# Second attention of a two-block model: the strided branches grouped by residue mod 4

**Profile.** One profiled execution on the slowest core, in us unless ns is written; L12 is line 12 of the kernel. 1 busy time (PEld: TensorE's weight loads), 2 busy tenths in 40 slices (PEclk: granted clock), 3 DMA queues, 4 the chain that ended last, 5 costly groups with the idle time before them and its releaser, 6 DMA issues.

```text
span 3053.9 us, 34662 instructions
## 1 busy us (share of the span) xinstructions
PE 2798.6 (92%) x11710; PEld 1771.9 (58%) x11710; DVE 1928.1 (63%) x5020; ACT 888.7 (29%) x1684; POOL 1189.5 (39%) x838
## 2 busy tenths in 40 slices
PE   9898999977778877799999999999999999999998
PEld 3345444432223322244448777888888877788887
DVE  8956777788888887777765985444032177554411
ACT  4732111111111111121113884222132167522222
POOL 5302333444434433343330334444444433344443
PEclk9999999999999999899999999999999999999999
DMA  3128999999999998999996112223223222122232
GB/s 126 54 89 346 420 420 413 403 421 421 421 421 421 421 422 359 407 420 419 414 414 204 50 53 83 96 96 102 95 86 100 82 84 81 43 96 96 96 104 75
DMA packets 128930, 715.86 MB, mean 234 GB/s; under 512 B 15815, under 2 KB 20583, under 8 KB 62952
## 3 DMA queue, kind: packets, MB, share of 16 engines
q0 software_dynamic: 74352, 543.04, 43.1%
q1 hardware_dynamic: 53368, 168.63, 16.3%
q10 hardware_dynamic: 1072, 2.47, 0.2%
HBM read 711.74 MB, written 2.34 MB: 234 GB/s over the span
## 4 chain that ended last, share of the span: by engine, by line
PE 45%; DMA 21%; issue 14%; DVE 8%; POOL 8%; ACT 3%; another core or an unknown queue 0%; POOLq 0%; SPq 0%; DVEq 0%; ACTq 0%
DMA arena<-in_peer_uv,arena 16%; PE ps L530 15%; PE ps L764 12%; POOL w_lo L408 6%; DMA ring<-in_peer_uv,arena 3%; PE ps L1893 3%; PE ps L1331 2%; PE ps L1345 2%; DVE arena L1048 2%; PE ps L1317 2%; PE ps L795 2%; PE ps L1954 2%; POOL arena L1110 2%; DMA n<-in_peer_uv,arena 1%; PE ps L711 1%
## 5 line engine op out<-in xcount | busy, mean ns | idle before, releaser
L764 PE MATMUL ps<-arena 128*128 128x512 f32 x1792 | 842.0, 615 | 145.9 <-DVE arena L1059 142.4
L1110 POOL DMA_INDIRECT arena<-in_peer_uv,arena x448 | 473.2, 1056 | 796.7 <-PE ps L764 647.1
L764 PEld LDWEIGHTS ps<-arena 128*128 128x128 f32 x1792 | 336.9, 195 | 602.4 <-issue 351.5
L1048 DVE CUSTOM_DVE_ANT_0 arena<-arena,sq 128x1024 f32<-128x1024 f32 x448 | 531.4, 1223 | 242.4 <-DMA arena<-in_peer_uv,arena 237.6
L408 POOL TENSOR_TENSOR w_lo<-ring,w_hi 128x1024 fp32r<-128x1024 f32 (+1 forms) x156 | 416.7, 2671 | 511.4 <-ACT w_hi L421 511.4
L530 PE MATMUL ps<-n_hi,w_hi 128*128 128x512 f32 x992 | 388.4, 392 | 0.7 <-issue 0.4
L530 PE MATMUL ps<-n_hi,w_lo 128*128 128x512 f32 x992 | 388.1, 391 | 0.0
L530 PE MATMUL ps<-n_lo,w_hi 128*128 128x512 f32 x992 | 385.7, 393 | 0.2 <-DVE n_lo L457 0.2
L912 ACT ACTIVATE arena<-arena,tok_scale 128x2 f32<-128x2 f32 x256 | 75.7, 296 | 1051.1 <-DVE arena L1048 1051.1
L421 ACT CAST w_hi<-ring 128x1024 fp32r<-128x1024 f32 (+1 forms) x156 | 173.8, 1114 | 652.0 <-PE ps L530 652.0
L530 PEld LDWEIGHTS ps<-n_hi,w_hi 128*128 128x128 f32 x992 | 186.2, 188 | 44.8 <-issue 2.6
(11 more groups left out here) (314 smaller groups left out, 4096.4 us busy)
## 6 DMA issues: line engine op xcount, KB each, us to landing
ring<-in_a_up SPq DMA_DIRECT2D x44, 512.0 KB
ring<-in_b_up SPq DMA_DIRECT2D x44, 512.0 KB
ring<-in_a_in SPq DMA_DIRECT2D x40, 512.0 KB
ring<-in_w_q SPq DMA_DIRECT2D x32, 512.0 KB
ring<-in_b_q SPq DMA_DIRECT2D x24, 512.0 KB
ring<-in_a_down SPq DMA_DIRECT2D x16, 704.0 KB
ring<-in_b_down SPq DMA_DIRECT2D x16, 704.0 KB
ring<-in_w_in SPq DMA_DIRECT2D x16, 512.0 KB
```

The lines of the kernel that those rows point to most:

```text
L764: mm = pe.matmul(bank(2 * (tt % 2) + q), diag[:, no % DIAGS, r, :], uvrow[p][r][:, D + 512 * q:D + 512 * q + 512], start=slot + r == 0, st ...
L1048: ins = dve.tensor_tensor_reduce(out=u, in0=u, in1=ntok[:, tt, :], scale=1.0, scalar=0.0, op0=ALU.mult, op1=ALU.add, accum_out=dots[:, p, ...
L1110: pool.indirect_dma_start(uvrow[p][r], None, t["peer_uv"], bass.IndirectOffsetOnAxis(ap=expert_id[:, tt, slot + r:slot + r + 1], axis=0)). ...
```

**Old kernel.**

| what | value |
| --- | --- |
| time, median of 3 runs | 3058.39 us (3057.18 to 3060.39) |
| span of the profiled execution | 3053.9 us |
| PE busy in the span | 2798.6 us (92%) |
| DVE, ACT, POOL busy | 1928.1 (63%), 888.7 (29%), 1189.5 us (39%) |
| first and last score matmul of the second attention on the chain of waits | 2448.96 and 2610.99 us |

**Task.**

```python
DILATIONS = ((128, 1), (512, 4), (2048, 16))
...
def dilated_attention(h, w_q, k_shared, v_shared, w_out, rel_bias):
    B, S, _ = h.shape
    q = (h @ w_q).reshape(B, S, N_DIL, N_KV, GQA_R, HEAD_DIM)
    outs, lses = [], []
    for gi, (window, dilation) in enumerate(DILATIONS):
        o, lse = dilated_group_attention(q[:, :, gi], k_shared[:, :, gi], v_shared[:, :, gi], dilation, window, rel_bias)
        outs.append(o)
        lses.append(lse)
    alpha = jax.nn.softmax(jnp.stack(lses, axis=-1), axis=-1)
    o = jnp.einsum('bsgrdi,bsgri->bsgrd', jnp.stack(outs, axis=-1), alpha)
    return o.reshape(B, S, D_MODEL).astype(h.dtype) @ w_out
```

**Change tried.** Queries, keys and values of branches 1 and 2 are stored in groups of equal position mod 4, as their bank is drained. Their scores are computed only between a query and keys of the same residue: for each branch, residue and head one matmul with 32 stationary query columns, 64 rows and 32(qt+1) key columns, into the 32 PSUM rows of that residue. A step then has 18 score matmuls (16 of them of that form) where it had 6, and its scores fill two banks, one for each head; steps take turns on two pairs of banks. The turned blocks of a step fit two banks, and a pair of heads has 14 near blocks and 16 far ones where it had 54 in all. The values of branches 1 and 2 are multiplied once for each pair of heads, over the four query tiles together. The scaling of head 1 is all on GpSimd. Bias tables are a quarter as wide for branches 1 and 2, four pairs of heads deep, and loaded by 12 transfers for each pair. The first attention keeps its work; its functions lose the layer argument.

```diff
+RES = 4
+RUN = P // RES
 ROWS = {
-    "sel": (511, 639, lambda d: d >= 0),
-    "win": (383, 511, lambda d: (d >= 0) & (d <= 255)),
-    "dil0": (255, 383, lambda d: (d >= 0) & (d <= 128)),
-    "dil1": (511, 639, lambda d: (d >= 0) & (d % 4 == 0)),
-    "dil2": (511, 639, lambda d: (d >= 0) & (d % 16 == 0)),
+    "sel": (511, 639, 1, lambda d: d >= 0),
+    "win": (383, 511, 1, lambda d: (d >= 0) & (d <= 255)),
+    "dil0": (255, 383, 1, lambda d: (d >= 0) & (d <= 128)),
+    "dil1": (P - 1, P - 1 + RUN, RES, lambda d: d >= 0),
+    "dil2": (P - 1, P - 1 + RUN, RES, lambda d: (d >= 0) & (d % 16 == 0)),
 }
...
         qB, kvB, vtokB = b.take(24, T), b.take(12, T), b.take(3, TT, 256)
-        ptB = b.take(2, 20 * P)
-        pB = Pieces([b.take(2 * 1280), b.take(2 * 1280), kvB.rearrange("p a b -> p (a b)")[:, 6 * T:6 * T + 2 * 1280]])
-        mxB, denB, invB = b.take(3, 2, 4), b.take(3, 2), b.take(3, 2)
-        tabB = n[:, :, :].rearrange("p a b -> p (a b)").rearrange("p (x y d) -> p x y d", x=2, y=2)
-        tabB0 = [x[:, :].rearrange("p (y d) -> p y d", y=2) for x in (std, rstd)]
+        ptFar = b.take(2, 4 * RES, TT * RUN)
+        assert b.at <= ARENA - 4 * 11 * P
+        ptNear = b.take(2, 4 * P)
+        pB = b.take(3, 2, 4 * P)
+        mxB, denB, invB = b.take(3, 2, 3), b.take(3, 2), b.take(3, 2)
+        TABS = 4
+        tabB = n[:, :, :].rearrange("p a b -> p (a b)").rearrange("p (x y d) -> p x y d", x=TABS, y=2)
+        first_near = std[:, :].rearrange("p (y d) -> p y d", y=2)
+        first_far = ring[:, 0:2, D:D + 2 * P]
...
+        def by_residue(ap):
+            return ap.rearrange("p (k r) -> p r k", r=RES)[:, ::-1, ::-1]
+        def near_columns(ap, qt):
+            return ap.rearrange("p (r a k) -> p r a k", r=RES, a=TT)[:, :, TT - 1 - qt, :]
+        def spans(s):
+            it, qt = divmod(s, TT)
+            return it, qt, it // GR, min(2, qt + 1) * P, RUN * (qt + 1)
+        def joined(s):
+            it, qt = divmod(s, TT)
+            return it > 0 and qt == TT - 1
+        def reads_before(s):
+            return sum(2 if joined(x) else 4 for x in range(s))
+        def reduces_before(s):
+            return sum(not joined(x) for x in range(s))
+        def score_bank(s, half):
+            return 2 * (s % 2) + half
+        def dilated_pe(pe):
+            def scores(s):
+                it, qt, gp, near, far = spans(s)
+                if s >= 2:
+                    pe.wait_ge(LB.bank_read, reads_before(s - 1))
+                rows = [slice(64 * half, 64 * half + 64) for half in range(2)]
+                for half in range(2):
+                    pe.matmul(ps[:, score_bank(s, half), 2 * P - near:2 * P], qB[rows[half], it, P * qt:P * qt + P],
+                              kvB[rows[half], gp, P * (qt + 1) - near:P * (qt + 1)], start=True, stop=True)
+                for d in (1, 2):
+                    for r in range(RES):
+                        at, q, keys = P * (d + 2) - far, P * r + RUN * (TT - 1 - qt), P * (RES - 1 - r)
+                        for half in range(2):
+                            mm = pe.matmul(ps[RUN * r:RUN * r + RUN, score_bank(s, half), at:at + far],
+                                           qB[rows[half], 8 * d + it, q:q + RUN], kvB[rows[half], 2 * d + gp, keys:keys + far],
+                                           start=True, stop=True)
+                mm.then_inc(LB.scores_ready, 1)
+            def turn(s):
+                it, qt, gp, near, far = spans(s)
+                near_bank, far_bank = turn_bank(2 * s), turn_bank(2 * s + 1)
+                if s >= 2:
+                    pe.wait_ge(LB.far_copied, s - 1)
+                for half in range(2):
+                    pe.wait_ge((LB.scaled, LB.scaled_rest)[half], s + 1)
+                    for x in range(near // P):
+                        at = near * half + P * x
+                        tr = pe.transpose(ps[:, near_bank, at:at + P], pB[:, s % 3, half, P * x:P * x + P], ident)
+                    if half:
+                        tr.then_inc(LB.turned, 1)
+                    elif s:
+                        pe.wait_ge(LB.near_copied, s)
+                    for d in range(2):
+                        at = P * (2 * half + d)
+                        tr = pe.transpose(ps[0:far, far_bank, at:at + P], pB[:, s % 3, half, near + far * d:near + far * (d + 1)],
+                                          ident)
+                tr.then_inc(LB.turned, 1)
+            def near_values(s):
+                it, qt, gp, near, far = spans(s)
+                pe.wait_ge(LB.near_copied, s + 1)
+                if qt == 0 and it:
+                    pe.wait_ge(LB.o_drained, it)
+                for x in range(near // P):
+                    for half in range(2):
+                        lo = 64 * half
+                        kv, at = 64 * (2 * gp + half), near * half + P * x
+                        mm = pe.matmul(near_columns(bank(OUT_BANK)[lo:lo + 64], qt), vtokB[:, 0, qt + 1 - near // P + x, kv:kv + 64], ptNear[:, s % 2, at:at + P],
+                                       start=qt == 0, stop=False)
+                mm.then_inc(LB.near_done, 1)
+            def far_values(it):
+                gp = it // GR
+                pe.wait_ge(LB.far_copied, TT * (it + 1))
+                for d in (1, 2):
+                    for r in range(RES):
+                        for half in range(2):
+                            kv = 64 * (2 * gp + half)
+                            mm = pe.matmul(ps[64 * half:64 * half + 64, OUT_BANK, P * r:P * r + P],
+                                           vtokB[:, d, RES - 1 - r, kv:kv + 64], ptFar[:, it % 2, RES * (2 * half + d - 1) + r, :],
+                                           start=False, stop=d == 2 and r == RES - 1)
+                mm.then_inc(LB.pv_done, 1)
+            scores(0)
+            for s in range(STEPS + 2):
+                if s + 1 < STEPS:
+                    scores(s + 1)
+                if s >= 2:
+                    near_values(s - 2)
+                    if (s - 2) % TT == TT - 1:
+                        far_values((s - 2) // TT)
+                if 1 <= s <= STEPS:
+                    turn(s - 1)
+        def dilated_dve(dve):
+            def row_max(s):
+                it, qt, gp, near, far = spans(s)
+                if qt == 0:
+                        dve.wait_ge(LB.tab_in[it % TABS], 16 * LOADS * (1 + (it > TABS)))
+                    else:
+                        dve.wait_ge(first_tabs_in, 16 * LOADS)
+                if s >= 3:
+                    dve.wait_ge(LB.turned, 2 * (s - 2))
+                    dve.wait_ge(LB.exp_done, s - 2)
+                apart(dve)
+                dve.wait_ge(LB.scores_ready, s + 1)
+                near_tab = tabB[:, it % TABS, :, 0:2 * P] if it else first_near
+                far_tab = tabB[:, it % TABS, :, 2 * P:4 * P] if it else first_far
+                def biased(to, src, tab, half, slot):
+                    dve.tensor_tensor_reduce(out=to, in0=src, in1=tab, scale=1.0, scalar=-FLOOR, op0=ALU.add, op1=ALU.min,
+                                             accum_out=mxB[:, s % 3, half, slot:slot + 1]).then_inc(LB.bank_read, 1)
+                for half in range(2):
+                    pr, src = pB[:, s % 3, half, :], bank(score_bank(s, half))
+                    if joined(s):
+                        biased(pr, src, tabB[:, it % TABS, half, :], half, 2)
+                        continue
+                    biased(pr[:, 0:near], src[:, 2 * P - near:2 * P], near_tab[:, half, 2 * P - near:2 * P], half, 0)
+                    to = pr[:, near:near + 2 * far].rearrange("p (d c) -> p d c", d=2)
+                    parts = (x.rearrange("p (d c) -> p d c", d=2)[:, :, P - far:P] for x in (src[:, 2 * P:4 * P], far_tab[:, half, :]))
+                    biased(to, *parts, half, 1)
+                if not joined(s):
+                    dve.wait_ge(LB.bank_read, reads_before(s + 1))
+                    dve.tensor_reduce(mxB[:, s % 3, :, 2:3], mxB[:, s % 3, :, 0:2], AX_X, ALU.min).then_inc(LB.max_ready, 1)
+            def scale(s):
+                it, qt, gp, near, far = spans(s)
+                dve.wait_ge(LB.exp_done, s + 1)
+                dve.reciprocal(invB[:, s % 3], denB[:, s % 3]).then_inc(LB.inv_ready, 1)
+                dve.wait_ge(LB.inv_ready, s + 1)
+                pr = pB[:, s % 3, 0, 0:near + 2 * far]
+                dve.tensor_scalar(pr, pr, invB[:, s % 3, 0:1], None, ALU.mult).then_inc(LB.scaled, 1)
+            for s in range(STEPS + 1):
+                if s < STEPS:
+                    row_max(s)
+                if s:
+                    scale(s - 1)
+        def dilated_pool(pool):
+            for s in range(STEPS):
+                it, qt, gp, near, far = spans(s)
+                pool.wait_ge(LB.inv_ready, s + 1)
+                pr = pB[:, s % 3, 1, 0:near + 2 * far]
```

(219 more changed lines are left out.)

188 lines of the change are left out of this document (60 added, 128 removed).

**Forecast.** TensorE's own work bounds the second attention: scores 9.2, values 3.8 and turns 4.3 us make 17.3 us a pair, 4.6 less, 37 us over eight pairs, minus 4 us given back: 3025 us, between 3002 and 3052.

**Effect.** The kernel now needs 2.6% less time.

The changed kernel takes 2981.57 us (2973.29 to 2983.94) beside 3058.76 us for the kernel before, a ratio of 0.9742 with a 95% interval of 0.9727 to 0.9757: 77 us less, or 74 to 83. The forecast was 3025 us, 3002 to 3052.

A forecast was written before the change was run, and what follows sets the result against it.

The forecast's parts named there:

- what bounds the stage: Second attention: TensorE bounds it, 162 of 174 us busy; its own work fills the about 22 us of a pair.
- turns and values: TensorE, a pair of heads after the change: 30 turns left, 4.3 us, and 60 value records, 3.8 us.
- old prices: TensorE's prices in the kernel before: 144 ns a turn, 64 ns a value record.
- the old pair: TensorE, a pair of heads before the change: scores 7.2, values 6.9, turns 7.8 us, together 21.9 us.
- the price of a small score record: Scores with 32 stationary columns: 64 ns a record, taken from value records; 2.3 us a step, 9.2 us a pair.
- give-back of 4 us: Taken off the gain: longer drain of the queries, clearing the turned buffer, one more matmul shape change a step.
- the floor: Other engines' two-step chain, score block to turn: about 7.5 us, 15 us a pair; total hardly below 3002 us.
- The other side: Score records of 32 columns cost 98 ns: scores 14.1 us a pair, total about 3065 us; slower given 0.07.

**Why the direction was right and the size wrong.**

**The cause.** The second attention was bound by TensorE before and is bound by it now, and the change cut TensorE's work for a pair of heads from 21.99 to 12.17 us: turns 4.5 us less, with the waits between them, scores 2.7, values 2.6. Eight pairs give 78.6 us; the stage became 79 us shorter and the kernel 77 us faster. How the gain divides is read from the two timelines; of the three, a run put back the turns and a run added score records, none put back the values. The 24 turns put back cost 2.40 us of the 4.5, so about 2 us of those are the waits between groups of turns.

**Right: what bounds the stage.** The forecast took TensorE's own work as the pace. With 24 turns a pair put back, the pair grew by 2.40 of the 2.64 us that 24 turns take at the 110 ns between them on that kernel's timeline. With the scaling of one head moved from GpSimd to VectorE, a pair gained only 0.21 us. With all scores in one pair of PSUM banks the pair stayed at 12.16 us: the second pair of banks saves 2.6 us while the stage fills and nothing for each pair.

**Right: turns and values.** The forecast multiplied the counts that are left, 30 turns and 60 value records a pair, by their old prices: 4.3 and 3.8 us. They measured 4.08 and 3.88 us. That the old pair came out right too, 21.9 us for 21.99, was partly luck: read with their modelled ends, scores and values were 0.7 us too high (7.2 and 6.9 for 6.93 and 6.50 us), and the turns, without their waits, 0.8 us too low (7.8 for 8.56 us).

**Wrong: the price of a small score record.** The forecast gave all 144 score records of a pair the price of a value record, 64 ns, so 9.2 us, and expected the scores to become dearer. They measured 4.21 us: 16 near records 2.32 us and 128 far records 1.89 us, 15 ns each. The 64 ns were the wrong price because the value records already use two halves of the array: those of the two heads alternate between them, so that 24 records in 1.46 us are 12 on each half, 122 ns each. A far score record takes one part of eight, and the forecast did not ask how many would run at once. The 5.0 us too many, over eight pairs, are 40 of the 43 us by which the forecast missed. Most of the rest is a give-back of 4 us for the drain of the queries, the clearing and the changes of shape; the last drain in front of the stage grew only from 0.69 to 1.07 us.

**Why they are so cheap.** A far score matmul uses 64 rows and 32 columns of the array, an eighth of it, and the 16 of a step spread over all eight parts. Extra records spread likewise cost 11 ns each on the pace; as many extra records on one part alone cost 34 to 112 ns each on TensorE, 8.5 us a pair, and gave back 66 of the 79 us that the stage had gained (the median of that kernel's total lost all 77 us; some 15 us of it are not explained). So it is neither the short stream nor the few stationary columns that makes them cheap, but that the parts work at the same time. The Trainium skill, "TensorEngine Tiling (Array Packing)", section Tiling Modes, says that different tiles can execute weight loads and matmuls in parallel; the trace agrees, with 11 ns a record on the pace when spread and 67 ns (8.52 us over 128) on one part. The extra records on one part also all write one place in PSUM, and no run separates the two; but the 32 far value records of a pair, which write changing places, take 1.84 us, 115 ns each on their half, the same as the 112 ns. A first idea, that neighbours in the order must lie on different parts, fell: with four records in a row on one part a pair took only 0.13 us longer. Why that order costs so little was not tested.

**Wrong: the floor.** The forecast put a floor of 15 us a pair under the time, from a chain of two steps (scores, maxima, inverse, GpSimd, turn) of 7.5 us, with 2.3 us of scores in it. A score block measured 1.05 us in the mean, which alone brings the sum to 6.25 us, still a little above the 6.1 us that TensorE takes for two steps. The sum also took GpSimd's widest scaling, 2.0 us, for every step; the four steps of a pair measured 0.88, 1.47, 1.67 and 1.86 us, 1.47 in the mean, and with that the chain is about 5.7 us, below TensorE. So the floor held the wrong price and the widest step, and kept the lower bound of the range at 3002 us.

**The other side.** The way to a slower kernel was a price of 98 ns for a record with 32 stationary columns. Only records heaped on one part come near it: up to 112 ns.

Open are why the order of the records costs so little, and the two groups of times of the kernel with the extra records on one part, three near 3040 and seven from 3054 to 3063 us.

**What to carry to other kernels.**

Where TensorE bounds an attention, skip the scores that a mask would throw away even if that turns 6 matmuls into 18: count the work of the busiest part of the array before the matmuls, and spread small ones evenly over all parts. The count still matters for the shortest: with 32 columns, doubling the spread records took their block from 0.29 to 0.69 us, though eight records alone on one part would take 0.27. The turns and values that vanish with the masked scores are worth more than the scores themselves (7.1 of 9.8 us here), and their old prices carry over. When a term has no row of its own shape, look how many parts of the array were at work in the row that the price comes from, price the term both alone and in parallel, and let the range, and any floor that holds that term, reach both.

**What the runs showed of the hardware.**

What a float32 record of 64 rows and 32 stationary columns costs depends on how many share its part of the array. In the run with as many on one part, 32 records spread over eight parts took 0.24 us from start to start with streams of 32 columns and 0.46 us with 128, and 32 records on one part 1.10 and 3.58 us, about 5 to 8 times as long. With 128 columns the 0.46 us are what the four records of one part take alone (4 x 112 ns); with 32 columns 0.24 us is more than 4 x 34 ns = 0.14 us, so there something else sets the time.

The Trainium skill, "TensorEngine Tiling (Array Packing)", section Performance Considerations, gives each matmul an overhead of about 60 cycles; as an estimate from it, 25 ns at 2.4 GHz, the level granted in this stage. The trace of the run with every far score matmul twice is near it if a float32 matmul with its two records counts once: 16 more spread matmuls added 0.40 us to a block with 32 columns and as much to one with 64, 25 ns each. The 16 spread ones in the run with the extra records on one part took 15 ns each (0.24 us), so no run here settles what the overhead counts. On one part it does not show as a cost on top of the stream: from 32 to 128 columns a record grows by 0.81 ns a column, which leaves 8 ns of its 34.

A float32 turn of 128 x 128 costs 110 ns in a row (eight in 0.88 us where turns were put back) and 100 ns on the pace; it costs no less when its block has only 32 columns (two in 0.22 us).
